# Three reorderings in a four-layer decoder kernel: the last attention logarithms, a gate at the end of the up phase, and the width of the last tile

**Profiler page.** One profiled execution on the slowest core, in us unless ns is written; L12 is line 12 of the kernel. 1 busy time (PEld: TensorE's weight loads), 2 busy tenths in 40 slices (PEclk: granted clock), 3 DMA queues, 4 the chain that ended last, 5 costly groups with the idle time before them and its releaser, 6 DMA issues.

```text
span 3117.6 us, 50894 instructions; the slowest of 8 cores (3112.8 to 3117.6 us)
## 1 busy us (share of the span) xinstructions
PE 2985.6 (96%) x16896; PEld 1456.7 (47%) x16896; DVE 2198.3 (71%) x3339; ACT 2028.6 (65%) x3849; POOL 173.7 (6%) x333
## 2 busy tenths in 40 slices
PE   7999979999999999999999999999999997999997
PEld 3666534444444444444444444444466663444444
DVE  4444489779777579869866798697643347996983
ACT  5666778659642269749745697497456667874972
POOL 0000000000000010000000100000000000000000
PEclk9999999999999999999999999999999999999999
DMA  6111234434422264444433644444311113444644
GB/s 152 33 32 28 35 61 75 84 66 75 83 50 41 47 106 75 79 71 75 81 55 52 106 78 82 69 77 81 59 32 32 32 21 62 76 76 81 122 78 99
DMA packets 57282, 211.79 MB, mean 68 GB/s; under 512 B 6592, under 2 KB 9280, under 8 KB 57024
## 3 DMA queue, kind: packets, MB, share of 16 engines
q0 software_dynamic: 47232, 191.39, 36.9%
q1 hardware_dynamic: 8064, 15.04, 1.6%
q10 hardware_dynamic: 1728, 2.10, 0.3%
HBM read 391.47 MB, written 8.39 MB: 128 GB/s over the span
## 4 chain that ended last, share of the span: by engine, by line
PE 78%; DVE 9%; issue 6%; ACT 6%; DMA 1%; ACTq 0%; DVEq 0%; SPq 0%; POOLq 0%
PE PS L137 78%; DVE SCR L137 4%; ACT SCR L137 4%; DVE XN L137 3%; ACT SB L137 1%; DVE BIG L137 1%; DVE X L137 0%; DMA X<-xT 0%; DVE SB L137 0%; ACT XN L137 0%; DMA WB<-wqkv 0%; ACTq L103 0%; ACT BIG L137 0%; DVEq L103 0%; ACT L137 0%
## 5 line engine op out<-in xcount | busy, mean ns | idle before, releaser
L137 PE MATMUL PS<-XN,WB 128*128 128x512 bf16 x8192 | 1810.1, 380 | 16.4 <-DVE XN L137 8.3
L137 PEld LDWEIGHTS PS<-XN,WB 128*128 128x128 bf16 x8192 | 793.7, 98 | 988.5 <-issue 54.9
L137 DVE SCALAR_TENSOR_TENSOR SCR<-SCR,DWV 128x512 f32<-128x512 f32 x1408 | 965.7, 742 | 7.1 <-ACT SCR L137 0.4
L137 ACT ACTIVATE SCR<-PS 128x512 f32<-128x512 f32 (+1 forms) x995 | 602.4, 607 | 418.8 <-PE PS L137 364.3
L137 PE MATMUL PS<-BIG,WB 128*128 128x512 bf16 (+1 forms) x3698 | 822.1, 377 | 8.5 <-DVE BIG L137 7.3
L137 PEld LDWEIGHTS PS<-BIG,WB 128*128 128x128 bf16 x3698 | 362.2, 98 | 432.1 <-issue 20.9
L137 ACT ACTIVATE SCR<-PS,DWV 128x512 f32<-128x512 f32 x704 | 486.7, 691 | 14.2 <-ACT SCR L137 0.4
L137 ACT ACTIVATE SCR<-SCR 128x512 f32<-128x512 f32 (+2 forms) x671 | 330.5, 518 | 75.8 <-DVE SCR L137 63.7
L137 DVE TENSOR_TENSOR BIG<-SCR 128x512 bf16<-128x512 f32 (+2 forms) x450 | 309.7, 690 | 92.3 <-ACT SCR L137 84.9
L137 ACT ACTIVATE SB<-PS 128x512 bf16<-128x512 f32 (+4 forms) x421 | 308.8, 735 | 37.2 <-PE PS L137 32.8
L137 ACT ACTIVATE BIG<-PS 128x512 bf16<-128x512 f32 (+1 forms) x284 | 169.1, 596 | 219.5 <-PE PS L137 219.0
(11 more groups left out here) (60 smaller groups left out, 968.0 us busy)
## 6 DMA issues: line engine op xcount, KB each, us to landing
WB<-wup POOLq DMA_DIRECT2D x176, 512.0 KB, 5.6
WB<-wdn POOLq DMA_DIRECT2D x64, 704.0 KB, 7.2
WB<-wqkv POOLq DMA_DIRECT2D x24, 768.0 KB, 6.8
WB<-wo POOLq DMA_DIRECT2D x16, 512.0 KB, 5.1
WB<-cwout POOLq DMA_DIRECT2D x16, 512.0 KB, 5.3
WB<-pwout POOLq DMA_DIRECT2D x16, 512.0 KB, 6.5
X<-xT SPq DMA_DIRECT2D x28, 256.0 KB, 13.9
WB<-cwin POOLq DMA_DIRECT2D x8, 768.0 KB, 7.0
```

What stands on the lines that cost most here:

```text
L137: return lambda e: getattr(e, fn)(*a, **k)
```

**Timings so far.**

| | us |
|---|---|
| median of 3 executions | 3117.74 |
| lowest | 3117.56 |
| profiled execution, own time | 3119.11 |
| profiled execution, span of the slowest core | 3117.6 |
| spans of all cores | 3112.8 to 3117.6 |

**Reference program.**

```python
def conv_ffn(x, w_up, w_dw, w_down):          # d_model 1024, d_ff 2816, width 3
    h = causal_depthwise_conv(x @ w_up, w_dw)
    g, u = jnp.split(h, 2, axis=-1)
    return (jax.nn.silu(g) * u) @ w_down

for i in range(DEPTH):                         # 4 layers; x is (8, 2048, 1024)
    h = rms_norm(x, norm_g[i, 0])
    # attention: three head groups of dilation 1, 4, 16, merged by softmax
    # denominators, then merged @ w_o  (512 -> 1024)
    h = mixer(h)
    x = x + rms_norm(h, norm_g[i, 1])
    h = conv_ffn(rms_norm(x, norm_g[i, 2]), ...)
    x = x + rms_norm(h, norm_g[i, 3])
```

**Modification.** In the last unit of an up phase (i is 21, second tile) the gate of the unit's first tile is emitted ahead of the four convolution operations. In the last down phase of the kernel the second token tile's last three chunks are computed 512 columns wide instead of twice 256, and stored so. In attention's projection the put-off list is run after the first unit of the third tile instead of the second.

```diff
@@ ffn, in the loop over units, ahead of the convolution taps
+                            if i == 21 and tt == 1:
+                                for f2 in pend2:
+                                    f2()
+                                pend2 = []
                             for k in (1, 0):
@@ ffn_down
-                nsub = 256 if final else 512
+                nsub = 512
                 order += [(m, 1, lo, nsub) for lo in range(0, 512, nsub) for m in range(first, 8)]
@@ attention
                 for ti, tile in enumerate(wo[2:]):
                     for fi, f in enumerate(tile):
                         f()
-                        if fi == 1:
+                        if ti == 0 and fi == 0:
                             run_lates()
@@ end of construct
             store_out(1024, 1536, "ost1")
-            store_out(1536, 1792, "ost2")
-            store_out(1792, 2048, "ost3")
-            P.wait_all("sp", ["ost0", "ost1", "ost2", "ost3"])
+            store_out(1536, 2048, "ost2")
+            P.wait_all("sp", ["ost0", "ost1", "ost2"])
```

More of the change, by code:

```diff
@@ L1413, in build_program @@
         P.unordered.update(["x%d%d" % (t, p) for t in range(4) for p in range(4)])
-        P.unordered.update(["cst", "ost0", "ost1", "ost2", "ost3"])
+        P.unordered.update(["cst", "ost0", "ost1", "ost2"])
         W = WMgr(P, dram, WB, Wd.rec)
```

**Predicted.** TensorE, busy 96% of the span, was taken as the bound: 3117.7 - 13.6 (logarithms) - 1.6 (gate) + 1.0 (last tile) = 3103.5 us. The range was 3099.0 to 3110.0 us, 8 times in 10.

**Effect.** The kernel now needs 0.87% less time.

The changed kernel takes 3091.33 us (median of 4, 3090.17 to 3091.97) where the kernel before, run beside it, took 3117.74 us (median of 3, 3117.56 to 3119.72). The ratio is 0.9913, 95% interval 0.9899 to 0.9927: 27 us less, within the 2% and about twice what was forecast. Some executions of these kernels are some per cent slower, with a lower granted clock on one die or on both, and they are left out of every comparison.

The account below looks back on a forecast made before the run.

Parts of the forecast that it names:

- the gate: End of up phases: TensorE's first down tile waits 0.20 us for it; eight such places give at most 1.6 us saved.
- the last tile: Last down phase: three whole tiles instead of 256-column pieces, with wide post-norm and larger last store; 1.0 us lost.
- the logarithms: Attention layers 0 and 3, third output tile: multiplies one unit earlier save 6.8 of 8.34 us each, 13.6 us.
- the post-norm that now starts later: Attention layers 0 and 3: sixteen VectorE operations delayed by 1.47 us and some ScalarE work; 1.5 us lost to next pre-norm.
- The start of the three wide tiles: Last down phase: put at 3085.84 us; 22 matmuls of about 0.216 us per tile, ending near 3100.7 us.
- the last post-norm: Last tile: VectorE must first finish tile 0, letting this start near 3103.8 us.
- its last wide add: Last tile's tail: eight wide scale and add pairs end near 3114.2 us, against 3113.7 us before.
- The last store: Kernel's end: a last store of 256 KB rather than 128 KB adds an estimated 0.5 us.

**Why the prediction was right and where it was wrong.**

The direction, the class (within 2%) and the main source were right; the size was 14.2 us forecast and about 27 us measured. Of the 13 us missing, some 9 lie in the gate, 3 in the last tile and 1.6 in the logarithms. The main cause of the outcome is in attention's output projection, in layers 0 and 3: two VectorE multiplies that normalise the last quarter of the heads were emitted behind sixteen post-norm operations, and ScalarE's eviction, which overwrites what they read, waited for them with TensorE behind it. With this piece alone the kernel's median was 15.5 us less, and the two stages took 15.2 us less (67.7 and 67.8 to 60.3 and 60.0 us). With only the logarithms asked for sooner and the multiplies left in their place it took what it did before (ratio 1.0000) with ScalarE waiting 8.64 us.

**The logarithms: 13.6 us forecast, 15.2 us measured.** The mechanism was read rightly: ScalarE's idle time is ended by the multiplies, and sixteen operations stand ahead of them in VectorE's queue. Of the 8.34 us that ScalarE waited in each layer, 1.5 us were written off to the post-norm that now starts later; measured, all but 0.5 to 0.9 us were won.

The page "PSUM — Partial Sum Buffer" of the Trainium skill says, in the section on engine and sequencer instructions, that the queues of ScalarE, VectorE and GpSimdE are strict first-in first-out. The traces agree: in the kernel with only the logarithms asked for sooner, the multiplies' inputs were ready at 2595.9 us, and they started at 2607.55 us, behind what stood in front.

**The gate: at most 1.6 us forecast, 10.6 us measured. This is the step that failed.** The gate is the last but one of an up phase, which the change emits ahead of four convolution operations. The prediction read one place, where TensorE waited 0.20 us for it, and multiplied that by the eight ends of up phases. That place was the exception. In the same trace the other five ends at which TensorE waited show 1.36 to 1.45 us, and other cores show 0.37 to 1.44 us at this very place. It was short on that core because its last up phase had taken 154.2 instead of 152.9 us: TensorE had already lost 1.09 us in it, and what it loses there it does not wait for the gate. The loss comes from a weight transfer, though the row of this core names ScalarE (first row below): the weights `WB<-wup` were issued at 2881.97 us and landed at 2896.84, 0.25 us before TensorE went on, and on another core the row of the same place names them (second row).

```profile
2897.09 1.24 PE L137 MATMUL PS<-XN,WB 128*128 128x512 bf16 x5 [1.09 <-ACT SCR L137]
```

```profile
2896.26 2.10 PE L137 MATMUL PS<-XN,WB 128*128 128x512 bf16 x9 [0.91 <-DMA WB<-wup]
```

Three cores lost 0.29, 0.91 and 1.09 us at this place and then waited 1.00, 0.37 and 0.20 us for the gate, 1.3 us together on each.

The page of the kernel before said without any further look that 0.20 us was not the rule: its group of matmuls on BIG was idle for VectorE's writes to BIG for 7.3 us in all, and eight waits of 0.20 us make 1.6. A wait taken from a single instance has to be checked against its group's total. Two of the eight ends had no wait at all, in the first halves of layers 0 and 3, where the two gates were made at 590.42 us, just in time for a tile begun at 586.89 us; their stages did not change. With the gate piece alone five down phases shrank by 1.5 to 2.0 us and the last by 2.2 us, of which 0.7 us came from TensorE's clock and not from the gate's wait.

**The last tile: 1.0 us more forecast, 1.9 us less measured.** Two terms were mis-sized.

- The start of the three wide tiles was put 1.7 us too late. The sum of squares of the chunk before is emitted after nine matmuls of the next tile, so the row of narrow matmuls at 3085.84 us, taken as their start, already had nine of them behind it; they began near 3084.1 us (thirteen wide matmuls of 0.216 us behind the row at 3081.33). Put on the time base of the kernel before (by the sum of squares at 3081.12 us, up to which both run alike), the last post-norm of the kernel with this piece alone starts at 3102.2 us, where 3103.8 had been forecast, and its last wide add ends at 3112.4 us, where 3114.2 had been forecast.
- The last store was given 0.5 us more for its doubled size; the end came 0.7 us sooner behind the last add. With narrow pieces and wide stores it came 0.3 us later, with the ranges of the cores overlapping. The longer spacing of the wide adds goes with the faster landing.

The TensorE side of it, in the timeline of the changed kernel:

```profile
3060.66 9.66 PE L137 MATMUL PS<-BIG,WB 128*128 128x512 bf16 x43
...
3070.50 0.38 PE L137 MATMUL PS<-SB,ONES 128*128 128x512 bf16 x1 [0.18 <-DVE SB L137]
3070.72 2.97 PE L137 MATMUL PS<-BIG,WB 128*128 128x512 bf16 x13
...
3074.63 0.38 PE L137 MATMUL PS<-SB,ONES 128*128 128x512 bf16 x1 [0.95 <-ACT SB L137]
```

And at the same place in the kernel before, where the chunks are cut in two:

```profile
3093.54 0.41 DVE L137 TENSOR_TENSOR SB<-SCR,SB 128x256 bf16<-128x256 f32 x1
...
3094.10 0.34 PE L137 MATMUL PS<-SB,ONES 128*128 128x256 bf16 x1 [3.29 <-DVE SB L137]
3094.24 4.20 PE L137 MATMUL PS<-BIG,WB 128*128 128x256 bf16 x22
```

TensorE waits 3.29 us there, as the sum of squares that it needs (the VectorE row) stands in VectorE's queue among tile 0's post-norm. Wide, each chunk lasts 4.75 us and VectorE is ahead: 0.18 us.

The page "Perfetto Trace Analysis" of the Trainium skill says, on optimizing Scalar and DVE operations, that where these engines are not saturated but cause bubbles on others, breaking up instructions may let work complete sooner. Here its condition does not hold where it matters: VectorE is busy 71% of the whole kernel, but from 3089.34 to 3100.2 us it works without a gap. The broken-up tile had the larger bubble, 3.29 against 0.18 us, and the kernel with the unbroken one ended 1.9 us sooner.

Together, each piece alone gave 15.5, 10.6 and 1.7 us, 27.8 us in sum, against about 27 us for all three. The logarithms act in stages of their own. The gate and the tile meet in the last down phase: alone they take 2.2 and 5.9 us off it, together 7.5, as the slow clock behind the 3.29 us wait can be saved only once.

**What to carry to other kernels.**

When an engine stands idle for a cheap operation, look at what stands ahead of that operation in its engine's queue, not at how early its inputs are made: moving two multiplies in front of sixteen operations, with their inputs made in time, won 15 us; making the inputs 4 us sooner won nothing by itself. A wait read at one place is not multiplied by the number of places before it agrees with the group's total on the page, and other cores of the same run are a free second sample. That holds for the name of the releaser too: one core named ScalarE for a wait that another put down to a transfer. At the end of this kernel, cutting the last tile in two did not pay, as the engine that must also work through the tile before it had no room for the extra steps.

**What the runs showed of the hardware.**

TensorE's clock after a wait was part of the price, and the sum had left it out. The windows of the kernel before (us; busy time of the engines; granted clock; DMA share) around the 3.29 us wait, and around the long wait in the projection:

```profile
3085.80:3090.80 5.00, 5.00 (x45) 4.20 (x43) 1.46 (x3) 3.71 (x7) 0.00 (x0) 1.00 0.00 0
...
3094.10:3096.00 1.90, 1.90 (x10) 1.33 (x11) 1.90 (x4) 0.00 (x0) 0.00 (x0) 0.52 0.53 202
3096.00:3098.30 2.30, 2.30 (x16) 1.73 (x15) 2.30 (x5) 0.66 (x2) 0.00 (x0) 0.66 0.50 189
3098.40:3103.30 4.90, 4.90 (x46) 4.20 (x43) 4.29 (x10) 2.12 (x6) 0.00 (x0) 1.00 0.52 186
...
2610.10:2612.20 2.10, 2.04 (x5) 0.74 (x6) 0.00 (x0) 0.95 (x2) 0.00 (x0) 0.50 0.00 0
```

Behind the idle stretch the granted clock is 0.52, then 0.66 on average, and then 1.00 again: half speed, 1.2 GHz, for a while. In those 4.2 us 22 narrow matmuls ran, which at the 0.113 us each of the stretch before would have taken 2.5 us.

Such a wait does not always bring the clock down, and more than half of the loss was hidden. In the kernel with the gate piece alone the same wait is followed by a granted clock of 1.00 on seven of the eight cores:

```profile
3083.36 0.27 PE L137 MATMUL PS<-SB,ONES 128*128 128x256 bf16 x1 [3.29 <-DVE SB L137]
3083.47 2.56 PE L137 MATMUL PS<-BIG,WB 128*128 128x256 bf16 x22
...
3092.54 0.27 PE L137 MATMUL PS<-SB,ONES 128*128 128x256 bf16 x1 [1.52 <-DVE SB L137]
```

The 22 matmuls take 2.56 us instead of 4.20, but TensorE then waits 1.52 us for VectorE instead of 0.63, and from the sum of squares of the first tile's chunk 6 to the last matmul it takes 24.86 us instead of 25.56. So the half-speed stretch cost 0.7 us here, behind a wait of 3.3 us. On the eighth core the clock fell as before; why it fell on one and not on the others is not shown.

The wide tile has no such stretch; the granted clock is 1.00 through its last 14 matmuls:

```profile
3070.50:3074.00 3.50, 3.18 (x14) 1.27 (x14) 3.50 (x6) 0.11 (x1) 0.00 (x0) 1.00 0.41 153
```

Of the 5.9 us that the wide tile won on TensorE, the difference in waits makes some 3.9 us and the half-speed stretch 1.6; with the clock staying up, the narrow pieces would have lost some 5.2 us. The projection pays for the clock too, before and after: the first 2 us behind its long wait run at 0.50, behind 11.18 us of waiting in the kernel before (last row above) and behind 4.82 us in the changed one (2582.83 to 2585.00 us).
